# The bisection of the index search, its small tensors in SBUF or in PSUM

### What is the reference?

```python
def dsa_branch(z, cos, sin, icos, isin):
    ...
    topk = min(DSA_TOPK, S // 4)          # 256 of 1024
    def block_fn(args):
        ...
        sc = jnp.einsum('bqhd,bsd->bqhs', iqb, ik).astype(f32) * (IDX_DIM ** -0.5)
        sc = jnp.einsum('bqhs,bqh->bqs', jax.nn.relu(sc), iwb.astype(f32))
        sc = jnp.where((key_pos[None, :] <= qpos[:, None])[None], sc, -jnp.inf)
        _, idx = lax.top_k(sc, topk)
        ...
for i in range(DEPTH_2):                  # 2 layers
    h = rms_norm(x, norm_g[i])
    z = h @ w_in[i]
    ...
```

### Which lines change?

The counts, the upper bounds during the search, the sum of the bounds and the two masks lie in the bank `pair[:, 0, :]`, which the index scores used before the search. The masks are 32 bits wide in place of 8. `lo`, `mid` and `w` stay in SBUF. The upper bounds are copied to PSUM ahead of the trips and back behind them; the counts of the scores read SBUF as before and put their sums into PSUM. The caller passes the bank: `search = dsa_search(..., pair[:, 0, :])`, and U8 gives way to `U32 = mybir.dt.uint32`.

```diff
-def dsa_search(ph, B, sc, junk):
-
-    mid, cnt, w = ph.sb("mid", [P, NS]), ph.sb("cnt", [P, NS]), ph.sb("w", [P, NS])
-    ge, lt = ph.sb("ge", [P, NS], U8), ph.sb("lt", [P, NS], U8)
+def dsa_search(ph, B, sc, junk, bank):
+
+    mid, w = ph.sb("mid", [P, NS]), ph.sb("w", [P, NS])
+    cnt, hi_p, both_ = bank[:, 0:NS], bank[:, 8:8 + NS], bank[:, 16:16 + NS]
+    ge, lt = bank[:, 24:24 + NS].bitcast(U32), bank[:, 32:32 + NS].bitcast(U32)
     step, passed = ph.sem("search_step"), ph.sem("search_passed")
     lo, hi = B["lo"], B["hi"]
-    PRE, PER = 8, 6 + NS
+    PRE, PER = 9, 6 + NS
     def search(dve):
         s = Steps(dve, step, 0, PRE)
 
         s(dve.tensor_tensor(w[:, :], hi[:, :], lo[:, :], ALU.subtract))
-        s(dve.scalar_tensor_tensor(cnt[:, :], lo[:, :], -1.0, lo[:, :], ALU.mult, ALU.max))
-        s(dve.tensor_scalar(cnt[:, :], cnt[:, :], 1e-6, 1e-35, ALU.mult, ALU.add))
-        s(dve.tensor_tensor(w[:, :], w[:, :], cnt[:, :], ALU.add))
+        s(dve.scalar_tensor_tensor(mid[:, :], lo[:, :], -1.0, lo[:, :], ALU.mult, ALU.max))
+        s(dve.tensor_scalar(mid[:, :], mid[:, :], 1e-6, 1e-35, ALU.mult, ALU.add))
+        s(dve.tensor_tensor(w[:, :], w[:, :], mid[:, :], ALU.add))
         s(dve.tensor_tensor(lo[:, :], lo[:, :], w[:, :], ALU.subtract))
-        s(dve.tensor_tensor(mid[:, :], lo[:, :], hi[:, :], ALU.add))
-        s(dve.tensor_scalar(mid[:, :], mid[:, :], 0.5, None, ALU.mult))
-        s(dve.memset(cnt[:, :], 0.0))
+        s(dve.tensor_copy(hi_p, hi[:, :]))
+        s(dve.tensor_tensor(both_, lo[:, :], hi_p, ALU.add))
+        s(dve.tensor_scalar(mid[:, :], both_, 0.5, None, ALU.mult))
+        s(dve.memset(cnt, 0.0))
         s.end()
         with dve.Fori(0, BISECT) as i:
             s = Steps(dve, step, 0, PER)
             s.base = PRE + i * PER
             for q in range(NS):
                 L = (q + T0 + 1) * P
-                s(dve.tensor_scalar(junk[:, q % 2, 0:L], sc[q][:, :], mid[:, q:q + 1], 0.0, ALU.is_gt, ALU.add, accum_out=cnt[:, q:q + 1]))
-            s(dve.tensor_scalar(ge[:, :], cnt[:, :], float(TOPK), None, ALU.is_ge))
-            s(dve.tensor_scalar(lt[:, :], cnt[:, :], float(TOPK), None, ALU.is_lt))
+                s(dve.tensor_scalar(junk[:, q % 2, 0:L], sc[q][:, :], mid[:, q:q + 1], 0.0, ALU.is_gt, ALU.add, accum_out=bank[:, q:q + 1]))
+            s(dve.tensor_scalar(ge, cnt, float(TOPK), None, ALU.is_ge))
+            s(dve.tensor_scalar(lt, cnt, float(TOPK), None, ALU.is_lt))
             s.settle(passed)
-            s(dve.copy_predicated(lo[:, :], ge[:, :], mid[:, :]))
+            s(dve.copy_predicated(lo[:, :], ge, mid[:, :]))
             s.settle(passed)
-            s(dve.copy_predicated(hi[:, :], lt[:, :], mid[:, :]))
-            s(dve.tensor_tensor(mid[:, :], lo[:, :], hi[:, :], ALU.add))
-            s(dve.tensor_scalar(mid[:, :], mid[:, :], 0.5, None, ALU.mult))
+            s(dve.copy_predicated(hi_p, lt, mid[:, :]))
+            s(dve.tensor_tensor(both_, lo[:, :], hi_p, ALU.add))
+            s(dve.tensor_scalar(mid[:, :], both_, 0.5, None, ALU.mult))
             s.end()
+        s = Steps(dve, step, 0, 1)
+        s.base = PRE + BISECT * PER
+        s(dve.tensor_copy(hi[:, :], hi_p))
+        s.end()
     return search
 
 
@@ -3324,7 +3330,7 @@
          root, kk_ready) = (ph.sem(n) for n in ("const_in mu_in made evicted roped turned placed scored relu summed ranged rstep zp_in gstep dstep "
                                                            "g_shifted d_shifted shaped n6_ready root kk_ready").split())
         w_in, stored = [Z["win_w"][l], ph.sem("w_in1")], [ph.sem(f"stored{j}") for j in range(2)]
-        search = dsa_search(ph, B, sc, rl.rearrange("p a b c -> p (a b c)").rearrange("p (j c) -> p j c", j=4))
+        search = dsa_search(ph, B, sc, rl.rearrange("p a b c -> p (a b c)").rearrange("p (j c) -> p j c", j=4), pair[:, 0, :])
         z2 = S["z2"][1:SEQ + 1, :]
 
         def shift(eng, i, step, q0, done):
```

More of the change, by code:

```diff
@@ L11 @@
 F32 = mybir.dt.float32
-U8 = mybir.dt.uint8
+U32 = mybir.dt.uint32
 BF16 = mybir.dt.bfloat16
```

### Where does the old version spend its time?

The page is one execution under the profiler, slowest core; times in us unless marked ns, Lnnn a source line. Parts: engine busy times, 40 slices in busy tenths (PEclk is TensorE's granted clock), DMA queues, the critical chain, the costliest instruction groups (busy, mean ns, idle before and its releaser), DMA issues. The chain is left out here.

```text
span 4010.6 us, 58154 instructions
## 1 busy us (share of the span) xinstructions
PE 3645.8 (91%) x22944; PEld 2327.5 (58%) x22944; DVE 2196.4 (55%) x4615; ACT 1152.6 (29%) x2493; POOL 480.2 (12%) x300
## 2 busy tenths in 40 slices
PE   5999859799999997999987987998999988898898
PEld 4555434685478544556565885444655655787344
DVE  3143466446764572688865553342489875653343
ACT  2121154220122011411134554222320114555222
POOL 0010013000110010022211111110003211121110
PEclk7999969899999998999998998998999999998899
DMA  6332331334433352123231204111023341202220
GB/s 217 137 115 88 109 114 71 111 104 158 170 110 118 148 187 64 32 78 106 85 108 50 75 19 162 54 60 57 27 60 88 105 137 53 59 30 102 94 78 23
DMA packets 234284, 377.17 MB, mean 94 GB/s; under 512 B 30742, under 2 KB 163870, under 8 KB 233014
## 3 DMA queue, kind: packets, MB, share of 16 engines
q1 hardware_dynamic: 234030, 373.58, 28.1%
HBM read 290.84 MB, written 69.08 MB: 90 GB/s over the span
## 5 line engine op out<-in xcount | busy, mean ns | idle before, releaser
L3403 PE MATMUL win_acc<-across_room,across_hT 128*128 128x384 f32 (+3 forms) x3072 | 908.5, 456 | 3.7 <-PEq L83 3.7
L3403 PEld LDWEIGHTS win_acc<-across_room,across_hT 128*128 128x128 f32 x3072 | 561.4, 191 | 345.3 <-issue 15.4
L2470 DVE TENSOR_SCALAR_CACHE_REDUCE win_rl<-d_sc,win_mid 128x384 f32<-128x384 f32 (+5 forms) x384 | 363.2, 946 | 41.0 <-DVE win_mid L2478 29.1
L3242 PE MATMUL tail_wo<-tail_w_out,across_room 128*128 128x512 f32 x512 | 229.0, 601 | 9.3 <-issue 9.3
L453 PE MATMUL zin_acc<-zin_wt,across_hT 128*128 128x512 f32 (+2 forms) x640 | 229.2, 513 | 0.0
L3464 ACT ACTIVATE d_ot<-win_acc 128x384 f32<-128x384 f32 (+1 forms) x144 | 67.1, 467 | 562.7 <-PE win_acc L3403 562.7
L3253 PE MATMUL tail_wg<-tail_w_gate,across_room 128*128 128x512 f32 x512 | 226.5, 597 | 1.0 <-DVE across_room L3083 1.0
L453 PEld LDWEIGHTS zin_acc<-zin_wt,across_hT 128*128 128x128 f32 x640 | 119.9, 190 | 98.3 <-issue 88.6
L3242 PEld LDWEIGHTS tail_wo<-tail_w_out,across_room 128*128 128x128 f32 x512 | 97.6, 193 | 128.3 <-issue 128.3
L1690 PE MATMUL mlp_bk<-across_hT,across_room 128*128 128x256 f32 x768 | 171.0, 379 | 0.0
L3253 PEld LDWEIGHTS tail_wg<-tail_w_gate,across_room 128*128 128x128 f32 x512 | 96.8, 192 | 117.4 <-issue 117.4
(11 more groups left out here) (492 smaller groups left out, 6852.0 us busy)
## 6 DMA issues: line engine op xcount, KB each, us to landing
across_room<-in_w SPq DMA_DIRECT2D x96, 1024.0 KB, 6.9
across_room<-in_w_in SPq DMA_DIRECT2D x18, 1536.0 KB, 8.4
s_z<-d_ot SPq DMA_DIRECT2D x14, 1536.0 KB, 6.6
across_room<-in_w_ada SPq DMA_DIRECT2D x8, 2048.0 KB
across_hT<-s_z SPq DMA_DIRECT2D x16, 832.0 KB, 5.6
win_zp<-d_ot SPq DMA_DIRECT2D x8, 1344.0 KB
front_w<-in_w_ada SPq DMA_DIRECT2D x4, 2048.0 KB, 15.5
zin_wt<-in_w_in SPq DMA_DIRECT2D x4, 2048.0 KB, 9.1
```

Source lines behind the costliest of these rows:

```text
L2470: s(dve.tensor_scalar(junk[:, q % 2, 0:L], sc[q][:, :], mid[:, q:q + 1], 0.0, ALU.is_gt, ALU.add, accum_out=cnt[:, q:q + 1]))
L3242: mm = pe.matmul(wo[:, c, :], yT[:, n % 2, q, :], W["out"][:, q, c * COL:(c + 1) * COL], start=q == 0, stop=q == KC - 1)
L3403: mm = pe.matmul(acc[:, u % RING, 0:w], hT[:, k, t * P:(t + 1) * P], wt[:, i % 2, k, 0:w], start=k == 0, stop=k == KC - 1)
```

### How long did it take before?

| what | layer 1, us | layer 2, us |
|---|---|---|
| GpSimd's elementwise operations, 3072 elements a row | 6.67 to 6.71 each | 6.67 (the last one) |
| search over; first operation on k begins | 2011.16 | 3249.02 |
| transfers of k's shifted rows quiet | 1993.5 | not read |
| last operation on k ends | 2035.85 | 3273.72 |
| issue of k's store and of the chunk's last store ends | 2036.86 | 3274.72 |
| last product of the phase ends | 2025.67 | 3263.88 |
| first product of the next phase begins | 2037.77 | 3275.80 |
| granted clock from the last product to the next phase | 0.62 | 0.65 |
| granted clock in the next 12 to 14 us | 0.82 | 0.81 |

### What was expected?

The prediction took TensorE to bound both projection phases, each followed by a gap of about 12 us waiting for VectorE. Gaps 20 us plus clock 2 us off 4008 gave 3986 us, range 3980 to 3997.

### Faster or slower?

Change in run time: -0.44%.

The kernel after the change takes 3988.86 us (median of four runs, 3986.85 to 3990.49) against 4006.03 us before, measured beside it: a ratio of 0.9956, 95% interval 0.9944 to 0.9968, which is 12.8 to 22.4 us less. The profiled execution spans 3988.0 us against 4010.6.

A forecast was written before the change was run, and what follows sets the result against it.

The forecast's parts named there:

- the step that was not: In the search: steps stall behind GpSimd when reading two tensors from SBUF; after the change no step of a trip does.
- That the gap is what counts, not the search: At each projection's end: TensorE's own end closes the phase once the search is 16 us shorter; gaps fall 10.0 and 9.8 us.
- three terms for what is left of a gap: Between projection and attention: last eviction 0.49 us, the store's issue 0.58, start of the next phase 0.9; about 2.1 us.
- That the stalls go: In the search's comparisons and predicated copies: about 51 us per search lost standing still, most of it expected to go.
- the prediction's sum: In the search: time above 172 ns in three rows of comparisons and predicated copies, 24 + 40 + 39 = 103 us.
- What PSUM costs: Twelve short steps per search trip: doubling them would add 1.5 us, 48 us in 32 trips; at most a third expected.
- The clock's 2 us: Behind the gap after projection: the clock, at 0.82 there, may give back 2 us more.
- The total: Whole kernel: 20 us from the gaps and 2 us from the clock, 4008 - 22 = 3986 us.

### Why was the prediction right, and the step that was not?

The main cause: before the change, small VectorE steps of the search stood still behind GpSimd's elementwise operations on SBUF, the search took 41 us longer in layer 1 and 45 us longer in layer 2 than it does now, and TensorE waited some 10 us longer at the end of each projection for the work on the k columns behind it. The gaps fell from 12.10 to 1.82 us and from 11.91 to 2.00 us, 20.2 us together; the medians differ by 17.2 us (interval 12.8 to 22.4). With the search left in SBUF and GpSimd's operations cut from 6.7 to 0.32 us, the kernel took 3986.56 us, the whole gain without any PSUM.

This is how such a stall looks in the trace of the kernel before (timeline, layer 1: start us, duration us):

```profile
1779.57 6.71 POOL L3335 TENSOR_TENSOR win_zp<-win_zp,d_ot 128x3072 f32<-128x3072 f32 x1 [236.28 <-DMA win_zp<-s_z]
...
1782.20 1.28 DVE L2470 TENSOR_SCALAR_CACHE_REDUCE win_rl<-d_sc,win_mid 128x1024 f32<-128x1024 f32 x1
...
1783.53 2.77 DVE L2471 TENSOR_SCALAR win_ge<-win_cnt 128x6 uint8<-128x6 f32 x1
...
1786.34 0.17 DVE L2472 TENSOR_SCALAR win_lt<-win_cnt 128x6 uint8<-128x6 f32 x1
1786.35 6.70 POOL L3337 TENSOR_TENSOR win_zp<-win_zp,across_room 128x3072 f32<-128x3072 f32 x1
1786.66 6.42 DVE L2474 COPY_PREDICATED d_lo<-win_ge,win_mid 128x6 f32<-128x6 uint8 x1
...
1793.13 6.67 POOL L3339 TENSOR_TENSOR d_ot<-d_ot,win_zp 128x3072 f32<-128x3072 f32 x1
1793.22 6.61 DVE L2476 COPY_PREDICATED d_hi<-win_lt,win_mid 128x6 f32<-128x6 uint8 x1
```

Each of the long steps (2.77, 6.42 and 6.61 us) ends 0.02 to 0.03 us after the GpSimd operation that was running when it began; steps of the same form that meet no such operation take 0.17 us. The second comparison, at 1786.34, has the same operands as the first. It averaged 174 ns, as it never began within a GpSimd operation: behind a stalled first comparison it came in the pause after one, here 0.01 us before the next began.

Point by point:

- **That the gap is what counts, not the search.** Predicted: TensorE's own end closes the phase as soon as the search is 16 us shorter, so the gaps give 10.0 and 9.8 us. Measured 10.3 and 9.9. (Its three terms for what is left of a gap, an eviction, the store's issue and the start of the next phase, add up to 1.97 us and not the 2.1 that it used; 1.82 and 2.00 were measured, and in layer 1 the issue took 0.36 us in place of 0.58.) With two trips more, 16.4 us of search, the kernel took 3987.44 us, and VectorE's wait for the k columns' rows fell from 24.3 to 7.8 us instead.
- **That the stalls go.** Predicted: about 51 us per search. In layer 1 the search fell from 306.3 us (1704.54 to 2010.87) to 265.0 (1705.41 to 1970.43), 41.3 us, and in layer 2 from 306.0 to 261.2. In layer 1 that is so although the accumulator reads cost it 11.3 us more (6 x 59 ns x 32 trips): some 53 us of stalls are gone. Added up step by step in the trace of the kernel before, 21 steps stood still, for 52.5 us in layer 1 and 56.3 in layer 2; after the change no step of six elements took over 0.18 us. One of the 21, a halving of the sum of the bounds, lost 6.4 us and was not in the prediction's sum.
- **What PSUM costs.** Predicted: at most a third of 48 us per search. It was these 11.3 us; the comparisons, copies and sums stayed at 165 to 173 ns.
- **Why the steps stalled: the step that failed.** The prediction gave one reason, two tensors read from SBUF, and said that no step of a trip does so after the change. The reason fits the copies: with only the masks put back in SBUF they averaged 449 and 810 ns. It does not fit the comparison, which read one tensor and averaged 551 ns. With its source or its output in PSUM it stayed at 165 and 168 ns. A step of six elements with one source stalled, then, when source and output both lay in SBUF. The halving of the sum, 32 bits wide on both sides, did so too, once, before the change (6.54 us, median 0.17); that one case speaks against the width of the output as the cause, and no run had a comparison with 32-bit masks wholly in SBUF. Nor does the reason fit the counts, which read the scores and `mid` from SBUF before the change and after it and never stalled: the count at 1782.20 above runs its 1.28 us inside a GpSimd operation. The forecast escaped because the change moved both the counts and the masks; that part is luck.
- **The clock's 2 us.** The granted clock behind the gap did rise, from 0.82 to 0.86 in layer 1 and from 0.81 to 0.88 in layer 2, but the stretches from there to the layers' ends fell by only 1.8 and 0.9 us in one pair of profiles. With 3.6 us and more between runs of one kernel, this term is neither shown nor refuted.
- **The total.** The prediction took 22 us off 4008 and came to 3986 us; 3988.86 was measured. Beside it the kernel before took 4006.03 us, so the gain was 17.2 us, and part of the closeness of the two times comes from the base, which was 2 us high. The 22 us lie just within the interval of 12.8 to 22.4.

The windows of the kernel after behind that gap, the clock in the last column but two:

```profile
core 0: us, PE busy (x) PEld busy (x) DVE busy (x) ACT busy (x) POOL busy (x), PEclk, DMA share, GB/s
...
2028.40:2040.70 12.30, 12.30 (x51) 9.48 (x52) 5.61 (x11) 3.15 (x9) 1.55 (x4) 0.86 0.87 268
...
3254.10:3268.40 14.30, 14.30 (x60) 10.77 (x61) 7.54 (x16) 3.81 (x12) 1.82 (x5) 0.88 0.76 284
```

Both kinds of stall fit what the Trainium skill states (SBUF — State Buffer, section "Who interferes with whom"): a VectorE instruction with two SBUF inputs contends with a GpSimd instruction that reads SBUF, as does a `tensor_scalar` in a mode that takes both of VectorE's ports, and the later one "fully blocks". The trace agrees, with copies of up to 6.67 us and comparisons of up to 6.33 us behind operations of 6.67 to 6.71 us; no row shows in which mode a comparison ran. By the same section the form that also writes out an accumulator does not enter those modes; the trace agrees, as the counts, with all operands in SBUF before the change, never took over 1.28 us.

### What carries over to other kernels?

Where a tiny VectorE step has a mean far above its median, look at what GpSimd was doing at its end: if the two end together, try one of the step's operands in PSUM. Here it was enough to move the mask of a copy, or the source or the output of a comparison; a copy with its output in PSUM and its mask in SBUF still averaged 810 ns. Then price the gain at the place where the phase ends: here 41 to 45 us off VectorE's chain were worth 10 in each layer, because TensorE's own work was that close behind, and once there is slack, further savings on the chain are worth nothing. When a time cannot tell two variants apart, as with half of the stalls and none, the means by instruction still can.

### What was not expected of the hardware?

- A count's accumulator read takes 142 ns into PSUM and 83 into SBUF, while steps of six elements cost the same from either: on average 165 to 173 ns with counts, sums and masks in PSUM, and 166 to 175 with all of it in SBUF and GpSimd's operations short. The Trainium skill's table (VectorE: DVE Perf Modes, section "The TRN2 errata") has 120 cycles for PSUM sources and 58 for SBUF, an estimated 65 ns more at 0.96 GHz; these rows do not show it, and the measurement decides.
- A predicated copy that writes `lo` in SBUF and reads `mid` there, with its mask in PSUM, ran in 169 to 173 ns all 64 times, 13 of them inside a GpSimd operation: its destination did not make it stall.
- A comparison stalled only with source and output both in SBUF (up to 6.33 us); one of the two in PSUM was enough to free it (164 to 169 ns).
